# Two gathers of compression chunks change places with the gather of a sample's last piece of cached keys

## The chip, the cores and the metric

The kernel runs on one core of a Trainium2 chip. The metric is the device time of one execution in microseconds (us), the median of several runs. A core has a matrix engine (PE, TensorE), a vector engine (DVE), a scalar engine (ACT), GpSimd (POOL, which here issues the gathers and does some subtractions), and a queue engine (SP) that issues plain loads. All transfers run on 16 DMA engines that the queues share.

## The reference

One inference step of a two-layer decoder for a prompt of 512 tokens and for 8 samples of 8 new tokens each, with 4096 cached positions per sample. Layer 0 mixes by pooling and a gated spatial product, layer 1 by a sparse attention with three branches; both have half-step SwiGLU blocks around the mixer. What bears on the change is the attention of layer 1 for the samples:

```python
full_cmp = jnp.concatenate([cmp_past, kv_cmp], axis=1)       # 4096 cached rows by page_table
kc = compress_blocks(full_cmp[:, :, 0], ...)                 # 32 rows -> one key, stride 16, a small MLP
vc = compress_blocks(full_cmp[:, :, 1], ...)
p_cmp = masked_softmax(q . kc * scale - slopes * dist_c)     # branch 1: compressed blocks
imp = selection_importance(sum of p_cmp over heads)
idx = top_k(imp, forced blocks first)                        # branch 2: 16 selected blocks of 64 keys
o_slc = softmax over the selected blocks' keys . values
o_win = softmax over the last 512 positions                  # branch 3: window
o = gates[0] * o_cmp + gates[1] * o_slc + gates[2] * o_win
```

## The kernel before, in words

The FFN blocks stream their weights through a ring of four slots and take most of the time. The change lies in the stage of the samples' attention, from about 1954 to 2683 us of the profiled execution. The 8 samples are worked off one after another, each in 12 units (`SU = 12`): unit 0 is the window of 512 cached keys, 1 the compressed blocks, 2 and 3 the 8 new tokens, and units 4 to 11 are the pieces 1 to 8 of the cached keys of the selection branch, 512 positions each, all read and masked. While the units of sample s run, the 32 phases of the compression of sample s+1 are worked off between them, two or three per unit (`PER`), so that PE always has a product to do.

**Key slots.** Pieces of cached keys and the window go through three slots (`NKEY = 3`, piece c in slot c modulo 3; `extras` holds slots 0 and 1, `big` slot 2). `key_load(s, c)` (L772) runs on POOL: it waits by `key_slot_read` (L484) until PE's product of the unit that read the slot last is done (for piece 8 unit 8, that is piece 5), and issues one indirect gather of 128 rows of 2048 floats, 1.05 MB. On PE, `keys(b, o, a)` (L2240) waits for the gather by `key_full` and transposes the piece (the products of L2254), two units ahead: piece 8, which belongs to unit 11, behind the first phase of unit 9's step. `scores` (L2274), `transposes` of the weights (L2293) and `output`, the product with the values (L2316), follow per unit.

**Chunk pairs.** The rows to be compressed come in groups G = 0 to 3 per sample, each of two gathers of the same size into one of two pairs of ring slots. `chunk_loads(s, G)` (L765) waits on POOL until DVE has turned all 8 phases of the group that lay in that pair before (`ch_turned`), and issues two gathers. On DVE, `turn` (the transpose at L1574) waits by `pair_full` for both gathers before the first phase of a group; ACT makes the high part (`high_phase`, L981), DVE the low part (L1415), and PE multiplies (`hidden_phase`, L2086 to L2088). The turns run three phases ahead of PE: the turn of phase 0 of sample s+2 stands in the second half of unit 10's step of sample s (`along`, L1586, at phase 29). On ACT its high part stands just ahead of the copy of unit 11's turned weights (`copy_unit`, L1131, the copy at L1008), for which PE's product of unit 11 waits.

**Orders written out by hand.** Every engine executes its instructions in program order. POOL's order is the loop at L827: per sample s piece 3 of s, the groups 2 and 3 of sample s+1, pieces 4 to 7, group 0 of sample s+2, piece 8, pieces 1 and 2 of sample s+1, group 1 of sample s+2. All of these share one DMA queue, that of POOL. SP's queue loads the window of the next sample (L636) once unit 9 of the present sample is done.

Of the kernel before, what the change touches and what calls it, by code (L numbers as in the profile page):

```python
# [145 lines left out]
def bass_hybrid_trunk_step(nc, a, consts, cdram, outs):  # L146
# [6 lines left out]
    with ctx:  # L153
# [330 lines left out]
        def key_slot_read(s, c):  # L484

            return s * SU + (1 if c == 3 else c + 1) if c >= 3 else (s - 1) * SU + c + 10
# [177 lines left out]
        def _(pool):  # L664
# [95 lines left out]
            def gather(dst, rows, at, full):  # L760

                pool.indirect_dma_start(out=dst, out_offset=None, in_=rows,
                                        in_offset=bass.IndirectOffsetOnAxis(ap=at, axis=0)).then_inc(full, 16)

            def chunk_loads(s, G):  # L765

                if s > 0 or G >= 2:
                    pool.wait_ge(ch_turned, XP + s * XS + 8 * (G - 2) + 8)
                for i in range(2):
                    gather(chunk_pairs[G % 2][:, i, :], cmp_rows, idxc[:, s * 8 + 2 * G + i:s * 8 + 2 * G + i + 1], pair_full[G % 2])  # L770

            def key_load(s, c):  # L772

                if s > 0 or c >= 3:
                    pool.wait_ge(o_ready, key_slot_read(s, c))
                gather(key_slots[c % NKEY], slc_rows, idx[:, (c - 1) % 4, 2 * s + (c - 1) // 4:2 * s + (c - 1) // 4 + 1],
                       key_full[c % NKEY])
# [49 lines left out]
            for s in range(DB):  # L827
                key_load(s, 3)
                if s + 1 < DB:
                    chunk_loads(s + 1, 2)  # L830
                    chunk_loads(s + 1, 3)
                for c in range(4, 8):
                    key_load(s, c)
                if s + 2 < DB:
                    chunk_loads(s + 2, 0)
                key_load(s, 8)
                if s + 1 < DB:
                    key_load(s + 1, 1)
                    key_load(s + 1, 2)
                if s + 2 < DB:  # L840
                    chunk_loads(s + 2, 1)
# [1574 lines left out]
```

## Time and profile before

| | us |
|---|---|
| median of three runs | 3229.52 |
| lowest and highest run | 3226.78, 3239.88 |
| the profiled execution, its own time | 3225.06 |
| its span (first to last instruction) | 3223.3 |
| PE busy | 3068.1 (95%) |
| mean granted clock of PE, as a share of full speed | 0.975 |

The span and all rows further down are of the one profiled execution; 1.8 us of its time lie around the span. PE's busy share is near the whole span, so what counts is where PE is idle and what released it. In the rows, DMA_INDIRECT at L762 is the instruction on POOL that issues a gather; the time from an issue to its landing is longer and stands in the rows of DMA issues and in the chain of waits.

### The profile page before, as it was taken

To read this page: it belongs to the slowest core of one execution; us is meant where nothing else is said; L and a number is where in the kernel's file an instruction comes from. 1 tells how busy PE (TensorE), PEld (TensorE's weight loads), DVE (VectorE), ACT (ScalarE), POOL (GpSimd) and SP (SyncE) were. 2 spreads that over 40 slices of the span, in tenths; PEclk is the share of its full clock that TensorE was granted. 3 is DMA by queue.
4 is the path that set the end of the run, shared out by engine and by line. 5 is a ranking of instruction groups with operands and counts; after the bars stand their busy time and mean duration, and the time that the engine had idled before them with its cause. 6 is when DMAs were issued, how large, how long until landed. Compare 5 with 4: busy or idle time off the path is not lost.

```text
span 3223.3 us, 55753 instructions
## 1 busy us (share of the span) xinstructions
PE 3068.1 (95%) x23756; PEld 2806.8 (87%) x23756; DVE 1237.3 (38%) x2515; ACT 972.4 (30%) x1564; POOL 929.4 (29%) x487
## 2 busy tenths in 40 slices
PE   8999999899999999999999899999999988999997
PEld 7999987689999899999898548887877866899997
DVE  2211343331113412114211667777777752311125
ACT  2111210031112311122311565555555551321112
POOL 3434320034333333333422442111111110333331
PEclk9999999999999999999997899999999999999998
DMA  7232221222322232324234003556555572223320
GB/s 165 62 101 73 69 86 42 67 79 64 99 72 69 79 83 67 104 55 87 72 92 171 16 1 118 199 195 216 191 197 210 199 208 66 79 62 94 80 69 29
DMA packets 365906, 329.32 MB, mean 102 GB/s; under 512 B 60469, under 2 KB 345397, under 8 KB 347920
## 3 DMA queue, kind: packets, MB, share of 16 engines
q1 hardware_dynamic: 343048, 181.98, 20.7%
q0 software_dynamic: 21216, 139.89, 12.3%
q10 hardware_dynamic: 1456, 4.78, 0.4%
q8 instruction: 140, 2.29, 0.3%
q14 instruction: 46, 0.38, 0.0%
HBM read 320.39 MB, written 14.58 MB: 104 GB/s over the span
## 4 chain that ended last, share of the span: by engine, by line
PE 85%; DVE 8%; DMA 3%; ACT 2%; issue 1%; POOL 1%; ACTq 0%; DVEq 0%; POOLq 0%
PE psum L1804 58%; PE psum L2086 3%; PE psum L2053 3%; PE psum L2088 3%; PE psum L2087 3%; PE psum L2274 2%; DMA big<-in_cache_l_slc_kv,idx 2%; PE psum L2166 1%; PE psum L2254 1%; PE psum L2188 1%; DVE w_room L1574 1%; DVE ch_lo L1415 1%; PE psum L2137 1%; PE psum L2316 1%; PE psum L1798 1%
## 5 line engine op out<-in xcount | busy, mean ns | idle before, releaser
L668 POOL TENSOR_TENSOR w_sp<-ring,w_sp 128x2048 fp32r<-128x2048 f32 (+2 forms) x162 | 678.1, 4186 | 1319.0 <-ACT w_sp L857 1039.3
L1804 PE MATMUL psum<-x_hi,w_sp 128*128 128x288 f32 x5888 | 1024.4, 297 | 18.4 <-ACT x_hi L937 7.5
L1804 PEld LDWEIGHTS psum<-x_hi,w_sp 128*128 128x128 f32 x5888 | 866.1, 189 | 25.7 <-ACT x_hi L937 11.0
L1804 PE MATMUL psum<-x_lo,w_sp 128*128 128x288 f32 x2944 | 621.1, 296 | 0.0
L1804 PE MATMUL psum<-h_hi,w_sp 128*128 128x288 f32 (+1 forms) x2816 | 502.1, 298 | 0.0
L1804 PEld LDWEIGHTS psum<-x_lo,w_sp 128*128 128x128 f32 x2944 | 471.0, 189 | 0.0
L1804 PEld LDWEIGHTS psum<-h_hi,w_sp 128*128 128x128 f32 (+1 forms) x2816 | 416.7, 189 | 10.4 <-issue 9.9
L857 ACT ACTIVATE w_sp<-ring 128x2048 fp32r<-128x2048 f32 (+1 forms) x162 | 275.6, 1701 | 453.7 <-PE psum L1804 406.6
L1255 DVE TENSOR_TENSOR h_hi<-act_tmp,psum 128x576 f32 (+1 forms) x88 | 66.4, 754 | 861.0 <-ACT act_tmp L891 861.0
L2086 PE MATMUL psum<-ch_hi,w_hi 128*128 128x256 f32 (+1 forms) x1056 | 323.7, 307 | 6.1 <-DVE ch_lo L1415 6.1
L891 ACT ACTIVATE act_tmp<-psum 128x576 f32<-128x576 f32 x88 | 57.4, 652 | 874.2 <-PE psum L1804 874.2
L2087 PE MATMUL psum<-ch_lo,w_hi 128*128 128x256 f32 (+1 forms) x1056 | 305.0, 289 | 0.0
L2088 PE MATMUL psum<-ch_hi,w_lo 128*128 128x256 f32 (+1 forms) x1056 | 304.9, 289 | 0.0
L1804 PE MATMUL psum<-h_lo,w_sp 128*128 128x288 f32 (+1 forms) x1408 | 301.5, 296 | 0.0
L1218 DVE SCALAR_TENSOR_TENSOR yT<-yT,psum 128x576 f32<-128x576 f32 (+1 forms) x80 | 60.4, 754 | 491.7 <-PE psum L1804 491.7
L2086 PEld LDWEIGHTS psum<-ch_hi,w_hi 128*128 128x128 f32 x1056 | 208.2, 197 | 24.1 <-issue 9.2
L1804 PEld LDWEIGHTS psum<-h_lo,w_sp 128*128 128x128 f32 (+1 forms) x1408 | 226.4, 189 | 0.0
L981 ACT ACTIVATE ch_hi<-w_room 128x512 fp32r<-128x512 f32 (+1 forms) x264 | 163.7, 621 | 158.6 <-DVE w_room L1574 136.8
L2087 PEld LDWEIGHTS psum<-ch_lo,w_hi 128*128 128x128 f32 x1056 | 208.6, 198 | 0.2
L2088 PEld LDWEIGHTS psum<-ch_hi,w_lo 128*128 128x128 f32 x1056 | 208.5, 197 | 0.0
L1574 DVE STREAM_TRANSPOSE w_room<-ring 128x512 f32<-128x512 f32 x256 | 180.3, 705 | 10.8 <-PE psum L2088 4.3
L1415 DVE TENSOR_TENSOR ch_lo<-w_room,ch_hi 128x512 fp32r<-128x512 f32 (+1 forms) x264 | 175.6, 666 | 3.3 <-ACT ch_hi L981 3.3
(276 smaller groups left out, 3396.0 us busy)
## 6 DMA issues: line engine op xcount, KB each, us to landing
ring<-in_w_ffn_in SPq DMA_DIRECT2D x168, 512.0 KB
ring<-in_w_ffn_out SPq DMA_DIRECT2D x32, 640.0 KB
ring<-in_w_ffn_out SPq DMA_DIRECT2D x32, 384.0 KB
ring<-in_w_ffn_out SPq DMA_DIRECT2D x32, 320.0 KB
extras<-in_cache_l_win_kv SPq DMA_DIRECT2D x8, 1024.0 KB, 6.2
out<-in_cache_l_win_kv SPq DMA_DIRECT2D x1, 8064.0 KB
ring<-in_w_in_even SPq DMA_DIRECT2D x6, 1024.0 KB
ring<-in_w_in_odd SPq DMA_DIRECT2D x6, 1024.0 KB
```

Source lines behind the costliest of these rows:

```text
L668: pool.tensor_tensor(w_sp[:, u % 2, 1, 0:w], ring[:, slot, 0:w], w_sp[:, u % 2, 0, 0:w].bitcast(F32), ALU.subtract).then_inc(lo_ready, 1)
L857: act.activation(w_sp[:, U % 2, 0, 0:w], ring[:, slot, 0:w], ACT.Copy).then_inc(hi_ready, 1)
L981: act.activation(ch_hi[:, u, :, 0:n], ch_raw[:, u, :, 0:n], ACT.Copy).then_inc(ch_high, 1)
L1255: dve.tensor_tensor(hh, gate, up, ALU.mult)
L1415: dve.tensor_tensor(ch_lo[:, u, :, 0:n], ch_raw[:, u, :, 0:n], ch_hi[:, u, :, 0:n].bitcast(F32), ALU.subtract)\
L1574: dve.transpose(ch_raw[:, pl].rearrange("p k (t c) -> p t k c", t=2), chunk_pairs[G % 2][:, :, c0:c0 + 256].rearrange("p t (k c) -> p t k ...
L1804: last = pe.matmul(out[:, c], lhsT, rhs[:, c * TH:(c + 1) * TH], start=start, stop=stop)
L2053: last = pe.matmul(psum[:, o0 * 512 + i * 256:o0 * 512 + (i + 1) * 256], xs[:, k, t0:t0 + P], ws[:, k, :], start=k == 0 and j == 0, stop=k ...
L2086: pe.matmul(out, w1_hi[:, v, r, 2 * pl + dh, :], hi, start=pl + dh + r == 0, stop=False)
L2087: pe.matmul(out, w1_hi[:, v, r, 2 * pl + dh, :], lo, start=False, stop=False)
L2088: last = pe.matmul(out, w1_lo[:, v, r, 2 * pl + dh, :], hi, start=False, stop=pl + dh + r == 5)
L2274: last = pe.matmul(bank(4 + a % 2)[rows, 0:w], qb[:, gp, rows], rhs, start=True, stop=True)
```

## The change

In POOL's loop the gather of piece 8 of sample s comes first, and the two gathers of group 0 of sample s+2 are issued behind it. In time, the two gathers then wait for PE's product of unit 8 of sample s as well, since POOL executes in order; piece 8 no longer has them ahead of it in POOL's DMA queue. Semaphores, counts, buffers and the other engines are as before. The lines exist for s = 0 to 5.

```diff
                 for c in range(4, 8):
                     key_load(s, c)
+                key_load(s, 8)
                 if s + 2 < DB:
                     chunk_loads(s + 2, 0)
-                key_load(s, 8)
                 if s + 1 < DB:
                     key_load(s + 1, 1)
                     key_load(s + 1, 2)
```

## Rows read from the trace of the kernel before

**Rows 1.** The page: busy time of each engine, and the chain of waits by engine
```profile
PE 3068.1 (95%) x23756; PEld 2806.8 (87%) x23756; DVE 1237.3 (38%) x2515; ACT 972.4 (30%) x1564; POOL 929.4 (29%) x487
...
PE 85%; DVE 8%; DMA 3%; ACT 2%; issue 1%; POOL 1%; ACTq 0%; DVEq 0%; POOLq 0%
```

**Rows 2.** Waits, 2020:2560; weight loads: engine, line, waited for, us, times, longest
```profile
PEld psum L2254 <- DMA big<-in_cache_l_slc_kv,idx: 11.7, 6, 2.6
```

**Rows 3.** Chain of waits, pieces in order of time: start us, length us, what
```profile
2247.72 8.74 DMA big<-in_cache_l_slc_kv,idx
2256.51 1.09 PE psum L2254 x8
...
2509.82 9.63 DMA big<-in_cache_l_slc_kv,idx
```

**Rows 4.** Timeline of POOL, 2241:2269 and 2503:2504: start us, us, instruction, idle before
```profile
2241.77 0.94 POOL L762 DMA_INDIRECT extras<-in_cache_l_slc_kv,idx  x1 [5.02 <-PE psum L2316]
2243.01 1.13 POOL L762 DMA_INDIRECT ring<-in_cache_l_cmp_kv,idxc  x1 [0.30 <-DVE w_room L1574]
...
2247.72 0.94 POOL L762 DMA_INDIRECT big<-in_cache_l_slc_kv,idx  x1 [2.34 <-PE psum L2316]
2261.36 0.93 POOL L762 DMA_INDIRECT extras<-in_cache_l_slc_kv,idx  x1 [12.70 <-PE psum L2316]
2266.21 0.94 POOL L762 DMA_INDIRECT big<-in_cache_l_slc_kv,idx  x1 [3.91 <-PE psum L2316]
...
2268.69 1.42 POOL L762 DMA_INDIRECT ring<-in_cache_l_cmp_kv,idxc  x1 [0.30 <-issue]
...
2503.87 0.94 POOL L762 DMA_INDIRECT extras<-in_cache_l_slc_kv,idx  x1 [5.01 <-PE psum L2316]
```

**Rows 5.** The same timeline of POOL in sample 6, 2599:2612
```profile
2599.82 0.94 POOL L762 DMA_INDIRECT big<-in_cache_l_slc_kv,idx  x1 [5.02 <-PE psum L2316]
2611.72 0.94 POOL L762 DMA_INDIRECT extras<-in_cache_l_slc_kv,idx  x1 [10.97 <-PE psum L2316]
```

**Rows 6.** Timeline of PE at the last piece, samples 0 and 1
```profile
2080.07 1.09 PE L2254 MATMUL psum<-cst,big 128*128 128x128 f32 x8 [1.78 <-DMA big<-in_cache_l_slc_kv,idx]
2082.95 1.08 PE L2274 MATMUL psum<-big 128*64 128x512 f32 x4
...
2167.74 1.26 PE L2254 MATMUL psum<-cst,big 128*128 128x128 f32 x8 [1.96 <-DMA big<-in_cache_l_slc_kv,idx]
2172.17 1.08 PE L2274 MATMUL psum<-big 128*64 128x512 f32 x4
```

**Rows 7.** Stretches: us, busy of PE, PEld, DVE, ACT, POOL, clock, DMA, GB/s
```profile
2168.00:2172.00 4.00, 4.00 (x24) 4.00 (x22) 0.00 (x0) 1.71 (x3) 0.00 (x0) 0.57 0.15 64
...
2246.00:2256.00 10.00, 9.00 (x120) 6.87 (x116) 6.66 (x17) 5.67 (x12) 0.94 (x1) 1.00 0.98 378
```

**Rows 8.** DMA issues 2266:2266.8, 2268.5:2269, 2605:2606: count, size, last us to landing
```profile
big<-in_cache_l_slc_kv,idx POOLq DMA_INDIRECT x1, 5.5
...
ring<-in_cache_l_cmp_kv,idxc POOLq DMA_INDIRECT x1, 9.3
...
extras<-in_cache_l_win_kv SPq DMA_DIRECT2D x1, 1024.0 KB, 5.8
```

**Rows 9.** Timeline of SP, 2241:2270
```profile
2253.44 0.35 SPq L636 DMA_DIRECT2D extras<-in_cache_l_win_kv  x1
```

**Rows 10.** Timelines of DVE, ACT and PE around the first turn of sample 4, 2262:2298
```profile
2262.84 0.70 DVE L1574 STREAM_TRANSPOSE w_room<-ring 128x512 f32<-128x512 f32 x1
...
2263.58 0.63 ACT L981 ACTIVATE ch_hi<-w_room 128x512 fp32r<-128x512 f32 x1 [0.25 <-DVE w_room L1574]
2264.60 0.60 ACT L1008 ACTIVATE w_room<-psum 128x512 f32<-128x512 f32 x1 [0.39 <-PE psum L2293]
...
2265.25 0.65 PE L2316 MATMUL psum<-big,w_room 128*32 128x64 f32 x32 [0.69 <-ACT w_room L1008]
...
2268.80 1.03 PE L2254 MATMUL psum<-cst,extras 128*128 128x128 f32 x8
...
2297.22 1.04 PE L2254 MATMUL psum<-cst,extras 128*128 128x128 f32 x8
```

## What is predicted

> **What bounds the kernel now.** I read the page first. PE is busy 95% of the span, and PE carries 85% of the chain of waits; DMA carries 3% of it [rows 1]. So the kernel runs at PE's pace, and a change of gathers can matter only where PE stands still for one. The waits of PE's weight loads show such a place: L2254, the transposes of a piece of cached keys, waited for a gather into the third key slot six times between 2020 and 2560 us, 11.7 us in all [rows 2]. The chain of waits shows the same six places as pieces of DMA; the one of sample 2 runs from 2247.72, the issue of the gather of piece 8, to 2256.46, where L2254 starts [rows 3]. The timeline of POOL shows why it takes 8.74 us: piece 7 is issued at 2241.77, the first of the two chunk gathers at 2243.01, the second right behind it, and only then piece 8 at 2247.72, when its slot comes free [rows 4]. These are four gathers of 1.05 MB (128 rows of 2048 floats) that follow one another, and the DMA engines are 0.98 busy at 378 GB/s meanwhile [rows 7]. Piece 8 stands behind 2.1 MB that nobody needs yet.
>
> Sample 6 is the control, since no chunk gathers stand ahead of its piece 8. From the issue of piece 8 to that of the next sample's piece 1 (two units of PE's work apart) it takes 2611.72 - 2599.82 = 11.90 us [rows 5]; sample 2 takes 2261.36 - 2247.72 = 13.64 us [rows 4]. The difference, 1.74 us, is the stall of one sample.
>
> **What the change removes.** The stalls of samples 0 to 5, the six in which both gathers exist (samples 6 and 7 have none to move): 11.7 us [rows 2]. Twice the stall costs more. In sample 0, idle 1.78 us, PE goes from L2254 at 2080.07 to L2274 at 2082.95 in 2.88 us; in sample 1, idle 1.96 us, the same work takes 2172.17 - 2167.74 = 4.43 us [rows 6], and the granted clock of that stretch is 0.57 [rows 7], partly at the lower of the two levels (1.2 of 2.4 GHz). Sample 5, with the longest wait, repeats sample 1. That is 2 x 1.55 = 3.1 us. Together 14.8 us, the most that the change can give back.
>
> Does all of it go? Piece 8 would be issued at the same moment, when unit 8's product has read its slot, with an empty queue ahead. A key gather that has two chunk gathers right behind it, as it would then have, exists: issued at 2266.21, it lands 5.5 us later [rows 4, 8]. Without the stall PE reaches L2254 at 2256.51 - 1.74 = 2254.77, 7.05 us after the issue. So piece 8 would be 1.5 us early, and the whole wait goes.
>
> **What it moves.** The two chunk gathers are no longer issued at 2243.01 but behind piece 8: they now wait on POOL for unit 8's product too. On the pattern of the gathers at 2266.21 to 2268.69 the second is issued 2.48 us behind the key gather, at about 2250.2. POOL itself is free until the next piece 1 at 2261.36 [rows 4], so their instructions, as many as before, cost nothing there. SP's queue carries what they now run into: the 1 MB load of the next sample's window keys, issued at 2253.44 [rows 9], 5.72 us behind piece 8. Before, it came when the gathers were nearly through.
>
> Who waits for the pair is DVE. Its turn of chunk 0 of the next sample but one (L1574) starts at 2262.84; ACT's copy of its high part (L981) follows at 2263.58, and behind that in ACT's order stands the copy of unit 11's turned weights (L1008) at 2264.60, after 0.39 us of idle time; PE's product of unit 11 has already waited 0.69 us for it [rows 10]. Without the stall the turn would come at 2261.10, 13.38 us after the issue of piece 8. A pair that lands up to 13.77 us after that issue (13.38 + 0.39) costs nothing; each us beyond it is a us of PE. DVE's own delay is covered for longer, since it waits for that product next.
>
> **When does the pair land?** No row has this transfer, so I bound it. Lower end: three gathers in a row without the window load, 2268.69 + 9.3 - 2266.21 = 11.78 us [rows 4, 8]: free. Upper end: four 1 MB transfers in a row, from piece 7 to piece 8 of sample 2, 2256.46 - 2241.77 = 14.69 us [rows 3, 4], and 2509.82 + 9.63 - 2503.87 = 15.58 us in sample 5, the slowest: 0.9 to 1.8 us of PE. A gain beyond zero cost is excluded, because nothing before the turn reads the pair. I take 11.78 + 1.05 MB / 378 GB/s = 14.55 us, since the window load has half of the pair's work still ahead of it when it comes, and equal shares would end it first. That lies nearest to the 14.69 of the sample. The cost is 14.55 - 13.77 = 0.78 us in each of six samples, 4.7 us. PE's idle time there becomes 0.69 + 0.78 = 1.47 us, less than the 1.78 after which the clock held [rows 6].
>
> The Trainium skill speaks against the change here: by "DMA: Bandwidth & Descriptors", section "Queues, rings and completion order", each DMA engine goes round the queues that have work and changes over at packet boundaries, so that SP's load is served among POOL's gathers although it was issued later. By that rule the pair ends behind the whole window load, at my 14.55 us or the row's 14.69; by strict order of issue it would end at 11.78 and the sum would be 14.8 us. No run here shows the load coming in the middle of gathers.
>
> **The sum.** 14.8 - 4.7 = 10.1 us less than the profiled execution's 3225.06 us: 3215.0. That execution is 4.5 us under the median of the three runs, 3229.52, so the forecast is 3219.4 us for a median, 0.31% less. Elsewhere I cost the change at nothing: the next piece 1 may queue behind the pair's end, but is read 36 us after its issue (2297.22 against 2261.36) [rows 4, 10]; the window load is read first at 2268.80 [rows 10], 15.4 us after its issue, against 5.8 us that it takes alone [rows 8]; and the second pair of chunks is issued where it was, behind piece 2.
>
> **The rivals.**
>
> The pair is in time. For it: the lower end, 11.78 us, leaves 2 us to spare, and the window load may run mostly on engines that the gathers leave idle. Against it: 0.98 busy engines in the stretch before. It gives the whole 14.8 us, 3214.7. The Trainium skill's "DMA: Bandwidth & Descriptors" has, in its section "Anatomy of one DMA", a fit for one transfer of 2 us and 436 KB per us; by it four transfers would take about 11.6 us, an estimate, and the pair would be in time; the row has 5.5 us for one gather where the fit gives 4.4, so the row decides.
>
> The new wait is worse than the old one. If the pair lands as in sample 5, 15.58 us after piece 8, PE loses 1.81 us and stands idle 0.69 + 1.81 = 2.50 us, longer than the 1.96 after which the clock fell; with 1.55 us for that it is 3.36 us against 2.47 saved (14.8 / 6). Six samples: 5.3 us slower, 3234.8. It decides from 13.77 + 1.27 = 15.04 us of landing on, where the idle time reaches 1.96 us. For it: two of six stalls did fall so. Against it: sample 2's own four in a row took 14.69 us, which is short of that point.
>
> The change doesn't do what it says: the chunk gathers behind piece 8 share the engines with it and hold it up as before, so nothing goes and the time stays 3229.5. Against it: the 5.5 us of the same pattern [rows 8].
>
> **How the numbers follow.** Forecast 0.56; the pair in time 0.22; the worse wait 0.13; no effect 0.06; 0.03 is left for none of these. The runs before spread by 13 us, and about 0.5% (16 us) is what a measurement of this kernel can tell from no change. None of the cases reaches it by itself: faster by more needs the whole 14.8 us and stalls in unprofiled runs a little above the profiled ones, a third of the 0.22 and a tenth of the forecast, 0.13; slower by more needs the worse wait and three times its price, 0.03; the same 0.84. The range, 3210 to 3232, goes from the whole gain, 3214.7, less the 4.5 us by which the profiled execution lies under its median, to the no-effect case and half of the worse wait's 5.3 us.
>
> **What would show it.** Right: no wait of L2254 for the third slot's gather in samples 0 to 5, key 8 landing in 5.5 to 5.8 us, 11.90 + 0.8 us between the issues of piece 8 and piece 1, no clock below 1.00 there, and a new wait of DVE L1574 for a gather into the ring, of about 1.2 us (14.55 - 13.38), with PE idle about 1.5 us before the product of unit 11. Wrong: L1574 waits for nothing (pair in time), or that idle time is near 2.5 us with a clock of about 0.57 after it, or L2254 still waits.

## The result, and the profile after

| | before | changed |
|---|---|---|
| median of 20 runs, us | 3233.22 | 3219.88 |
| lowest run, us | 3222.3 | 3211.62 |
| profiled execution, its own time, us | 3225.06 | 3220.91 |
| its span, us | 3223.3 | 3219.0 |
| mean granted clock of PE | 0.975 | 0.972 |

The ratio is 0.996, with a 95% interval of 0.9949 to 0.997: faster by 0.4%, beyond the measurement's uncertainty and within the 0.5% that the prediction set as the bound, though the interval's end passes it. The median lies 0.5 us from the forecast 3219.4, yet not because every term was right: the kernel before has a median of 3233.22 over 20 runs, 3.7 us above that of the three runs the forecast started from, and it lost 13.3 us where 10.1 were forecast. Two deviations cancel, so the closeness of the median is luck. One of the 20 runs of the kernel before took 3396.51 us, slower than all others by 4.7% or more; the ratio leaves it out, and without it the median would be 3233.08.

The page of the changed kernel, with the busy time of each engine and the chain by engine, as in [rows 1]:

```profile
PE 3073.1 (95%) x23756; PEld 2811.6 (87%) x23756; DVE 1238.1 (38%) x2515; ACT 972.3 (30%) x1564; POOL 931.9 (29%) x487
...
PE 84%; DVE 9%; DMA 3%; ACT 2%; issue 2%; POOL 1%; ACTq 0%; DVEq 0%; POOLq 0%
```

The shares hardly tell the kernels apart, and even the two spans differ by 4.3 us only. The timelines of POOL say why, first of the kernel before (first gather of the stage, piece 8 of sample 0):

```profile
1954.48 1.03 POOL L762 DMA_INDIRECT big<-in_cache_l_slc_kv,idx  x1 [6.89 <-PE psum L2166]
...
2071.01 0.94 POOL L762 DMA_INDIRECT big<-in_cache_l_slc_kv,idx  x1 [2.33 <-PE psum L2316]
```

then of the changed kernel (the same two, sample 2 with what follows its piece 8, and piece 8 of sample 6):

```profile
1962.10 1.03 POOL L762 DMA_INDIRECT big<-in_cache_l_slc_kv,idx  x1 [6.88 <-PE psum L2166]
...
2078.63 0.94 POOL L762 DMA_INDIRECT big<-in_cache_l_slc_kv,idx  x1 [5.01 <-PE psum L2316]
...
2249.63 0.94 POOL L762 DMA_INDIRECT big<-in_cache_l_slc_kv,idx  x1 [5.01 <-PE psum L2316]
2250.87 1.13 POOL L762 DMA_INDIRECT ring<-in_cache_l_cmp_kv,idxc  x1 [0.30 <-DVE w_room L1574]
2252.31 1.23 POOL L762 DMA_INDIRECT ring<-in_cache_l_cmp_kv,idxc  x1 [0.30 <-issue]
2261.54 0.94 POOL L762 DMA_INDIRECT extras<-in_cache_l_slc_kv,idx  x1 [8.00 <-PE psum L2316]
2266.38 0.94 POOL L762 DMA_INDIRECT big<-in_cache_l_slc_kv,idx  x1 [3.90 <-PE psum L2316]
...
2592.93 0.94 POOL L762 DMA_INDIRECT big<-in_cache_l_slc_kv,idx  x1 [5.01 <-PE psum L2316]
```

The profiled execution of the changed kernel comes to the stage 7.6 us later (1962.10 against 1954.48), before any changed instruction has run. From piece 8 of sample 0 to piece 8 of sample 6, the stretch with all six changed places, it needs 2592.93 - 2078.63 = 514.30 us, against 2599.82 - 2071.01 = 528.81 us before [rows 5]: 14.51 us less. That stretch is the measure used below. The 7.6 us are lost in code that is the same in both. One place is the stretch from 550 to 600 us, where the granted clock (third number from the end) differs; 0.07 of 50 us is nearly half of the 7.6. Before:

```profile
550.00:600.00 50.00, 41.86 (x188) 32.67 (x187) 28.56 (x55) 4.25 (x8) 0.58 (x1) 0.93 0.14 45
```

and in the changed kernel:

```profile
550.00:600.00 50.00, 41.85 (x174) 32.75 (x173) 28.70 (x55) 4.25 (x8) 0.59 (x1) 0.86 0.15 45
```

Such stretches come and go between executions (in its second one, below, the changed kernel issues piece 8 of sample 0 at 2071.99), which is why one pair of profiles can't weigh a change of this size and the medians are needed.

**The old wait.** From the issue of piece 8 to that of piece 1 sample 2 now takes 2261.54 - 2249.63 = 11.91 us, where it took 13.64 [rows 4]; all six samples lie at 11.90 to 11.91, on the 11.90 of the control [rows 5]. No wait of L2254 for a gather into the third slot is left between 2020 and 2560 us, where there were six [rows 2]. The DMA issues of sample 2, piece 8 and the second gather of the pair, with us to landing:

```profile
big<-in_cache_l_slc_kv,idx POOLq DMA_INDIRECT x1, 6.0
...
ring<-in_cache_l_cmp_kv,idxc POOLq DMA_INDIRECT x1, 10.7
```

Piece 8 lands 6.0 us after its issue (5.6 to 6.2 in the six samples), under the 7.05 that PE leaves. PE goes on without idle time (timeline of PE, sample 2):

```profile
2256.74 1.04 PE L2254 MATMUL psum<-cst,big 128*128 128x128 f32 x8
...
2259.57 1.08 PE L2274 MATMUL psum<-big 128*64 128x512 f32 x4
...
2265.42 0.65 PE L2316 MATMUL psum<-big,w_room 128*32 128x64 f32 x32 [0.69 <-ACT w_room L1008]
```

From L2254 to L2274 it takes 2.83 us, as in the control, sample 6, and no slower than any sample before (2.88 us and more), and the 4.43 us with a lower clock [rows 6] occur in no sample.

**The new wait.** The pair of sample 2 is complete at 2252.31 + 10.7 = 2263.01, 13.38 us after piece 8, just when the turn wants it, and PE's wait for the product of unit 11 is the old 0.69 us. DVE's waits between 2020 and 2560:

```profile
DVE w_room L1574 <- DMA ring<-in_cache_l_cmp_kv,idxc: 2.2, 4, 0.9
```

Four turns wait, 2.2 us in all. The longest wait, 0.95 us, is that of sample 5, whose pair lands 14.28 us after piece 8. There the timeline of DVE shows the turn,

```profile
2520.99 0.71 DVE L1574 STREAM_TRANSPOSE w_room<-ring 128x512 f32<-128x512 f32 x1 [0.95 <-DMA ring<-in_cache_l_cmp_kv,idxc]
```

that of ACT the high part and the copy of the weights behind it,

```profile
2521.74 0.63 ACT L981 ACTIVATE ch_hi<-w_room 128x512 fp32r<-128x512 f32 x1 [1.28 <-DVE w_room L1574]
2522.28 0.58 ACT L1008 ACTIVATE w_room<-psum 128x512 f32<-128x512 f32 x1
```

and that of PE the product, which waits 1.23 instead of 0.69 us:

```profile
2522.91 0.65 PE L2316 MATMUL psum<-big,w_room 128*32 128x64 f32 x32 [1.23 <-ACT w_room L1008]
```

So the path of the new wait is DVE's turn, ACT's copy, PE's product. It costs 0.54 us here and 0.15 us in sample 3, read from piece 1 to piece 2 (5.38 and 4.99 us, against 4.84 in the others), and nothing in the other four.

### The profile page after: what moved, and what is told of

It is laid out like the page before. It is cut to its first block, busy times and chain, and to the rows that moved or that the text cites. A ratio compares the mean times of both kernels' runs of the same rounds, so it can differ in the third digit from the quotient of the medians.

```text
span 3219.0 us, 55753 instructions
## 1 busy us (share of the span) xinstructions
PE 3073.1 (95%) x23756; PEld 2811.6 (87%) x23756; DVE 1238.1 (38%) x2515; ACT 972.3 (30%) x1564; POOL 931.9 (29%) x487
## 4 chain that ended last, share of the span: by engine, by line
PE 84%; DVE 9%; DMA 3%; ACT 2%; issue 2%; POOL 1%; ACTq 0%; DVEq 0%; POOLq 0%
PE psum L1804 58%; PE psum L2086 3%; PE psum L2053 3%; PE psum L2088 2%; PE psum L2087 2%; PE psum L2274 2%; DVE w_room L1574 1%; PE psum L2166 1%; DMA ring<-in_cache_l_cmp_kv,idxc 1%; PE psum L2188 1%; PE psum L2254 1%; DVE ch_lo L1415 1%; PE psum L2137 1%; PE psum L2316 1%; PE psum L1798 1%
```

## The experiments

The theory: piece 8 waited behind 2.1 MB of gathers that nobody needed yet; behind it, the pair is due 13.4 us after piece 8 for DVE and 13.8 for PE, and lands close to that because it shares the DMA engines with the window load. Three rivals are tried against it: that the gain lies in the clock elsewhere, that the window load costs the pair nothing, and that DVE's idle time covers a late pair.

**The change again.** The changed kernel itself, beside e1 to e3 on one chip.

> The changed kernel as it is, beside the others on one chip. My theory: the wait for piece 8 is gone in samples 0 to 5 (about 14.5 us with the clock), the second gather of the pair lands 13.6 to 14.3 us after the issue of piece 8, DVE's turn waits 0.2 to 0.9 us in some samples, and PE loses less than 1 us over all of them: 12 to 15 us under the kernel before. Rival: most of the 13 us lies in stretches of low clock elsewhere that come and go between executions; then this pair of kernels would differ by under 5 us.

Median 3219.35 against 3230.19 us, ratio 0.9969 (0.9956 to 0.9981). The two ends of the stretch in the timeline of POOL, piece 8 of samples 0 and 6:

```profile
2071.99 0.94 POOL L762 DMA_INDIRECT big<-in_cache_l_slc_kv,idx  x1 [5.02 <-PE psum L2316]
...
2587.47 0.94 POOL L762 DMA_INDIRECT big<-in_cache_l_slc_kv,idx  x1 [5.02 <-PE psum L2316]
```

515.48 us, 13.3 less than in the one profile of the kernel before: the gain lies in the stretch and comes back in another execution, so the rival of the clock elsewhere falls. The medians differ by 10.8 us, a little less than the 12 to 15 expected. The pair lands 12.7 to 14.3 us after piece 8 (so four of the six samples lie under the 13.6 to 14.3 us expected), and PE loses 0.59 us in sample 0, 0.23 in sample 2 and 0.01 in sample 1. The stretch is 1.2 us longer than in the first execution, mostly for a gather of piece 4 of sample 4 that took 8.0 us to land, away from the change.

**The window load a unit later.**

```diff
-                    sp.wait_ge(o_ready, b * SU - SU + 10)
+                    sp.wait_ge(o_ready, b * SU - SU + 11)
```

> The changed kernel, with SP's load of the next window released by unit 10's product instead of unit 9's, some 6 us later. Theory: the window load shares the DMA engines with the pair; without it the pair lands 11.7 to 12.2 us after the issue of piece 8, the four waits of DVE's turn are gone, the window still lands before the boundary reads it; time within 0.1% of the changed kernel, 0 to 2 us less. Rival (the three gathers alone take that long, the window load is served beside them for nothing): the pair lands at 13.6 us or later as before and the turn waits 2.2 us over four samples.

Median 3214.65 us, ratio 0.9949 (0.993 to 0.9968). The second gather of sample 2 is issued at 2244.95, 2.68 us behind piece 8, and the DMA issues have

```profile
ring<-in_cache_l_cmp_kv,idxc POOLq DMA_INDIRECT x1, 9.3
```

for it: 11.98 us after piece 8, and 11.6 to 12.7 over the six samples, where the changed kernel has 13.4 to 14.3. No turn waits. The stretch takes 513.63 us, 0.67 less than in the changed kernel, which is what its new wait cost (0.54 + 0.15). So the window load does delay the pair, by 1.7 us in the mean (13.70 against 12.00). The window itself lands 4.8 to 6.7 us after its later issue, in time. The intervals of this version and of the changed kernel overlap. The trace shows it 0.7 us ahead of the changed kernel; its median lies 4.7 us below on six runs, which is more than the 0 to 2 us expected and more than the trace explains.

**The pair split around piece 8.**

```diff
+                if s + 2 < DB:
+                    chunk_loads(s + 2, 0, [0])
                 key_load(s, 8)
                 if s + 2 < DB:
-                    chunk_loads(s + 2, 0)
+                    chunk_loads(s + 2, 0, [1])
```

> The first gather of the pair goes back ahead of piece 8, the second stays behind it. Theory (each transfer takes the queue for its own bytes and no longer): one gather, issued 4.7 us earlier, is nearly through when piece 8 comes, so piece 8 lands 6.0 to 6.8 us after its issue, under the 7.05 that PE allows, and the second gather lands by about 11.5 us: neither L2254 nor the turn waits; time equal to the changed kernel or 1 to 2 us less. Rival (whatever stands ahead of piece 8 costs it a full transfer, 2.7 us): piece 8 lands at 8.2 us, L2254 waits about 1.1 us in six samples, 6 to 8 us more than the changed kernel.

(`chunk_loads` takes the gathers to be issued as a third argument here.) Median 3218.97 us, ratio 0.9965 (0.9947 to 0.9983). DMA issues of sample 2, piece 8 and the second gather, issued 1.24 us later:

```profile
big<-in_cache_l_slc_kv,idx POOLq DMA_INDIRECT x1, 6.8
...
ring<-in_cache_l_cmp_kv,idxc POOLq DMA_INDIRECT x1, 8.3
```

Piece 8 lands after 5.8 to 6.8 us, the pair 8.7 to 9.5 us after piece 8: neither waits, and the stretch takes 513.64 us, the same floor as with the window later. The pair comes 2 us earlier than expected. A gather ahead of piece 8 costs it far less than a full transfer, as the theory has it. Of the two versions this has the wider margin at the pair, 4 us, but the smaller one at piece 8, which lands up to 6.8 of the 7.05 us that PE leaves.

**The pair held back one unit more.**

```diff
                 if s + 2 < DB:
+                    pool.wait_ge(o_ready, s * SU + 10)
                     chunk_loads(s + 2, 0)
```

> The pair is held back one unit more: POOL waits for unit 9's product ahead of it, so it is issued 5.95 us after piece 8, together with the window load. Theory (a pair that lands over 13.77 us after piece 8 costs PE a us per us, and a long idle time also the clock): it lands at 16 to 17.5 us, the turn waits 2.6 to 4.1 us and PE 2.2 to 3.7 us more, with 1.5 us for the clock: 22 to 31 us slower than the changed kernel, 8 to 18 us slower than the kernel before. Rival (DVE's idle time covers the wait): L1574 waits as long, but PE does not, and the time stays within 5 us of the changed kernel.

Median 3245.49 us, ratio to the kernel before 1.0054 (1.0035 to 1.0072): 26 us slower than the changed kernel. The profiled execution is the fastest of the six, 3228.74 us; its stretch takes 539.43 us, 25.1 more than in the changed kernel. The lines of `kernel.py` lie one further down here. The waits of PE and of DVE between 2020 and 2560, the product of unit 11 on PE in sample 2, and the stretch behind it:

```profile
PE psum L2317 <- ACT w_room L1009: 22.0, 6, 4.1
...
DVE w_room L1575 <- DMA ring<-in_cache_l_cmp_kv,idxc: 20.3, 6, 3.9
```

```profile
2261.87 1.08 PE L2317 MATMUL psum<-big,w_room 128*32 128x64 f32 x32 [3.70 <-ACT w_room L1009]
```

```profile
2262.00:2266.00 4.00, 4.00 (x46) 3.83 (x46) 2.00 (x8) 1.30 (x3) 2.13 (x3) 0.50 0.28 53
```

PE waits 3.70 instead of 0.69 us, and the granted clock of the next 4 us is 0.50, the lower of its two levels. Of DVE's 20.3 us PE loses 17.9, since its own waits there were 6 x 0.69 = 4.1 us before; the 2.4 us between are about the 0.39 us of ACT in each sample, so DVE's idle time covers nothing beyond what the prediction allowed. The pair is not only issued later here: it also comes behind the window load, whose bytes go first (rows in the last section). With the other kernels this gives the price of a late pair (landing of the second gather after the issue of piece 8; piece 1 to piece 2 as the time of unit 11, each from one sample's rows of POOL and of the DMA issues):

| kernel, sample | pair lands, us | piece 1 to piece 2, us |
|---|---|---|
| split, 2 | 9.54 | 4.84 |
| window later, 2 | 11.98 | 4.83 |
| changed, 2 | 13.38 | 4.84 |
| changed, 3 | 13.88 | 4.99 |
| changed, 5 | 14.28 | 5.38 |
| a unit later, 0 | 15.50 | 6.63 |
| a unit later, 2 | 16.69 | 8.29 |
| a unit later, 1 | 17.16 | 8.73 |

Up to 13.4 us it is free, and 4.84 + (landing - 13.77) meets 13.88, 14.28 and 15.50 within 0.1 us. The last two lie 0.5 us above, with the lower clock. In all six samples the boundary behind is longer too, by 0.5 to 1.6 us from piece 2 to piece 3. Sample 0, at 15.50, lands before the 16 to 17.5 us expected.

**The pair ahead of piece 7.** The edit is against the kernel before.

```diff
-                for c in range(4, 8):
+                for c in range(4, 7):
                     key_load(s, c)
-                key_load(s, 8)
                 if s + 2 < DB:
                     chunk_loads(s + 2, 0)
+                key_load(s, 7)
+                key_load(s, 8)
```

> The pair is issued a place earlier than in the kernel before, ahead of piece 7 and behind piece 6. Theory (any piece of keys that is issued behind a pair lands some 3 us late, wherever in the sample it stands): piece 7 now lands 8.4 to 9.6 us after its issue, L2254 waits for the second slot's gather in six samples, 7 to 12 us in all and with the clock up to 15; piece 8 lands in 5.5 to 6 us; the time is that of the kernel before within 5 us, 8 to 14 us above the changed kernel. Rival (the stall belonged to piece 8, because its slot comes free last): no wait at piece 7, the time of the changed kernel.

Median 3229.03 against 3230.53 us, ratio 1.0 (0.9987 to 1.0013). The waits of the weight loads, and the landing of piece 7 in sample 2 among the DMA issues:

```profile
PEld psum L2255 <- DMA extras<-in_cache_l_slc_kv,idx: 9.1, 6, 1.9
```

```profile
extras<-in_cache_l_slc_kv,idx POOLq DMA_INDIRECT x1, 8.5
```

Six waits again, now at piece 7 and its slot. Nothing is special about piece 8: piece 7, issued 4.7 us behind the first gather of a pair, lands 8.1 to 8.9 us after its issue and is late as piece 8 was. The waits, at most 1.9 us, are shorter than those of piece 8, and no product behind them is slower: the stretch takes 522.89 us, 8.6 more than in the changed kernel and 5.9 less than before, a difference to the kernel before that the medians don't show. Piece 8 itself took up to 7.0 us here, more than the 6 expected; it comes while the late piece 7 is still being moved, but 6.8 and 7.0 us occur without that too (next section).

**The new order for samples 0 to 2 alone.** Piece 8 ahead of the pair for `s < 3`, behind it from `s = 3` on.

> The new order for samples 0 to 2, the old one for samples 3 to 5. Theory (six separate stalls, each undone in its place): 11.9 us from piece 8 to the next piece 1 in samples 0 to 2, 13.3 to 16.1 us in samples 3 to 5, where L2254 waits three times, 3.5 to 7 us in all. Rival (an early delay is made up or passed on later): the stalls of samples 3 to 5 are longer or shorter than the 1.4 to 4.2 us above 11.9 that the kernel before had.

A single execution took 3228.31 us. From piece 8 to piece 1 the samples take 11.91, 11.91, 11.90, then 13.14, 14.38 and 14.47 us; the waits of the weight loads show the three that are left:

```profile
PEld psum L2257 <- DMA big<-in_cache_l_slc_kv,idx: 6.2, 3, 2.5
```

The stretch takes 521.50 us, 7.3 less than before, half of the gain. That it is just half is partly chance: the first three samples stalled 7.5 us before and pay 1.1 us for the new wait here (4.97, 5.46 and 5.21 us from piece 1 to piece 2), and the stall of sample 5 is 1.6 us shorter than in the profile before. Sample 3, at 13.14, lies a little under the range expected (13.3). The stalls are separate: the three that are left are still there, 6.3 us in sum where they were 7.5, so that nothing of the three that are undone is passed on to them.

## Why the prediction came out as it did

**What the change gives back** was right in place and size. Forecast 14.8 us: 11.7 of waits and 3.1 for the clock of samples 1 and 5. Measured: from 528.81 to the floor of 513.63 us, 15.2 us. That the clock's share goes with the stall is seen in the changed kernel, where no L2254 of the six is followed by slower products.

**Piece 8 would be early** was right: 5.6 to 6.2 us with two gathers right behind it, where 5.5 was read from a row and 7.05 was allowed. The margin is thinner than the 1.5 us forecast, though: in the second execution piece 8 took up to 6.8 us, and with the window later 7.0 once.

**Who waits for the pair, and from when it costs,** was right: DVE, ACT, PE in that order, free up to 13.77 us, a us per us beyond; the table above confirms it from 13.88 to 15.50. One detail was misplaced: the new stall was to lengthen the time from piece 8 to piece 1, and it lies between piece 1 and piece 2, since unit 10's product, which releases piece 1, comes ahead of it.

**When the pair lands** is the step that failed. Forecast 14.55 us in each sample, 4.7 us of PE in all; measured 13.4 to 14.3, in the mean 13.70, and 0.7 us. The lower end, 11.78 without the window load, was right (12.00 measured with the window later). The mis-sized term is the window load: it was put at 2.77 us, its whole time on busy engines, and measures 1.70 (13.70 less 12.00). The DMA queues (packets, MB, share of 16 engines) show where the difference lies. In sample 2 of the changed kernel the load is issued 5.71 us behind piece 8, at 2255.34, and the first gather of the pair lands at 2258.67; from 2255.34 to 2259.03 only POOL's queue has a line:

```profile
q0 software_dynamic: 186, 1.39, 94.9%
```

and from there to the pair's landing at 2263.01:

```profile
q1 hardware_dynamic: 140, 1.05, 62.4%
q0 software_dynamic: 72, 0.46, 27.5%
```

With the window later, POOL's queue moves the same last packets of the pair of sample 2 from 2251.67, as far behind piece 8, to the landing at 2254.25:

```profile
q0 software_dynamic: 72, 0.46, 42.3%
```

So the load moves nothing until the first gather and about half of the second one are through: POOL's queue has moved 2.69 of the three gathers' 3.15 MB from the issue of piece 8 to 2259.03. In the other samples too it moves nothing for 3.5 us. Then it runs beside the rest of the pair, which lands when practically the whole load has been moved, as the prediction had it. But the last 0.46 MB of the pair keep the engines only 42% busy by themselves. Of the load's 2.5 us of engine time (62.4% of 3.98 us), an estimate from these rows, some 1.1 us fall into what the pair leaves idle there, and 1.4 us (3.98 less 2.58) delay it. That its whole time would be added was the error. So the signs that the prediction named came weaker: DVE waits in four samples, at most 0.95 us where 1.2 was named, and PE stands idle for 0.69 to 1.23 us where 1.5 was named. By the rule that the prediction weighed, from the Trainium skill's "DMA: Bandwidth & Descriptors", section "Queues, rings and completion order", a DMA engine goes round the queues that have work and changes between them at packet boundaries only. The trace agrees with it as far as the load is served among the gathers; what holds the load back for so long was not tried by itself and stays open.

**The rivals.** The pair in time was nearer in its price (nothing, against 0.7 us measured and 4.7 forecast), though two samples of six are late; its reason, engines that the gathers leave idle, holds for a part of the load, the 1.1 us above. The worse wait exists, as the pair a unit later shows: at landings of 15.5 to 17.2 us it makes the kernel slower than before, 3245.49 us; but the change stays short of 15 us. No effect is excluded by the landing of piece 8. The chance of 0.84 for a result within 0.5% was met, at a ratio of 0.996 near its edge.

## What to carry to other kernels

Among gathers in one queue, order by who needs the bytes first, and read the price of a wrong order from the transfers that stand ahead, less what of them is already moved when the urgent one comes. A transfer moved back gets a new due time: find the first reader on the engine in order, and what stands behind that reader on each further engine, and compare with the landing of the same number of transfers in a row. Where the two are within a us, splitting the moved transfer around the urgent one, or moving a competing load, took the new wait away in these runs. Each has a price in margin, which is to be read too: the split leaves piece 8 0.25 us, and the window that was loaded later lands up to 6.7 us after its issue, where the next boundary reads it 7.7 us after.

## What the runs showed of the hardware that was not expected

A plain load on SP's queue, issued while gathers of POOL's queue were under way, moved nothing for over 3.5 us in all six samples (0 of 1.05 MB from 2255.34 to 2259.03), and took 8.3 to 9.5 us to land instead of the 5.8 [rows 8] that it takes alone. About 1 us of that is its ordinary start: in sample 6, with no gather under way, the first 0.02 MB move in the first us (2598.64 to 2599.64). It holds the other way round as well. With the pair a unit later, in sample 2, the first gather is issued 0.24 us behind the load, at 2249.02, and from there to 2252.90 the queues have:

```profile
q1 hardware_dynamic: 132, 1.05, 75.3%
q0 software_dynamic: 3, 0.02, 1.5%
```

Of these 3.88 us some 1.7 are the ordinary start of a gather (piece 8 of the same sample, issued at 2243.07 behind nothing, has moved 0.05 MB by 2244.80). In both cases the transfer that was issued second waited for the other queue's, by some 2.5 and 2 us.

The clock is no surprise after [rows 6] and has more rows now: idle times of 1.96 us [rows 6] and 2.41 us (sample 5 before, 0.57 in the 4 us from 2519.50) ahead of L2254 were followed by a slower stretch, 1.78 us was not [rows 6]; 3.70 us ahead of unit 11's product were followed by 4 us at 0.50.
